# Identity products on TensorE ahead of and between the first transposes of a hybrid encoder layer

## The diff under test

A helper issues matmuls of the 128x128 identity with itself into the first 128 columns of the last of the seven projection banks, and nothing reads them. Thirty-six are issued once the identity has landed, in front of the first transposes, and eight after each of the four groups of first transposes.

```diff
+            def idle_products(count):
+
+                for _ in range(count):
+                    e.matmul(PB[NB - 1][:, 0:128], lhsT=idb[:, :], rhs=idb[:, :], start=True, stop=True)
+
...
             e.wait_ge(d_idb, 16)
+            idle_products(36)
             for q in range(q0[1]):
                 n_transposes(q)
+                idle_products(8)
             for n in range(NALL):
                 i, c = n // 4, n % 4
```

## The program it belongs to

```python
def layer(h, p, ...):
    hn = rmsnorm(h, g_mix)
    proj = hn @ w_in                      # 1024 -> 3072
    hA, bA, cA, zA, vB, zB = split(proj)  # 512 channels each
    yA = bA * conv3(cA * hA) * silu(zA)
    yB = (pooled(vB) @ pool_w) * pool_scale * silu(zB)
    h = h + concat([yA, yB]) @ w_out
    gate = sigmoid(rmsnorm(h, g_ple) @ w_ple_gate)
    h = h + (p @ w_ple) * gate
# then a final rmsnorm
```

## Where the time went without the edit

| | |
|---|---|
| time, median of 3 runs (range) | 672.17 us (670.23 to 672.32) |
| the profiled execution: its own time / its span | 671.75 us / 670.0 us |
| spans of the 8 cores | 667.7 to 670.0 us |
| mean granted TensorE clock of the cores | 0.989 to 0.991 |
| TensorE busy (PE) | 628.5 us, 94% |
| ScalarE, VectorE, GpSimd busy | 351.2, 337.5, 267.8 us |
| DMA engines, mean busy share, 25 to 60 us | 0.94 to 1.03 in each 5 us |

### One profiled run, no edit

The page is one execution under the profiler, slowest core; times in us unless marked ns, Lnnn a source line. Parts: engine busy times, 40 slices in busy tenths (PEclk is TensorE's granted clock), DMA queues, the critical chain, the costliest instruction groups (busy, mean ns, idle before and its releaser), DMA issues.

```text
span 670.0 us, 11095 instructions; the slowest of 8 cores (667.7 to 670.0 us)
## 1 busy us (share of the span) xinstructions
PE 628.5 (94%) x3208; PEld 295.5 (44%) x3208; DVE 337.5 (50%) x586; ACT 351.2 (52%) x590; POOL 267.8 (40%) x334
## 2 busy tenths in 40 slices
PE   1879869999999999999999999999999999999993
PEld 1334644444444444444444444444444444444441
DVE  2377555545444544455544554444444544454554
ACT  4466575545555554555455555555564444444452
POOL 2145433533364236533364325433553326422442
PEclk9999889999999999999999999999999999999998
DMA  8996992734455433545444445633343333232122
GB/s 243 297 327 217 210 312 72 246 85 126 126 158 126 125 89 97 150 123 125 88 149 127 126 126 127 157 105 89 106 127 59 85 78 88 80 110 66 64 94 94
DMA packets 73129, 90.43 MB, mean 135 GB/s; under 512 B 52704, under 2 KB 53728, under 8 KB 73072
## 3 DMA queue, kind: packets, MB, share of 16 engines
q1 hardware_dynamic: 22288, 75.31, 34.5%
q10 hardware_dynamic: 49632, 12.33, 11.5%
q0 software_dynamic: 1152, 2.10, 2.2%
HBM read 62.02 MB, written 17.48 MB: 119 GB/s over the span
## 4 chain that ended last, share of the span: by engine, by line
PE 84%; issue 4%; DVE 4%; DMA 3%; POOL 2%; ACT 2%; DVEq 0%; SPq 0%; POOLq 0%; ACTq 0%
PE PB L426 42%; PE PB L481 17%; PE PB L488 17%; PE PB L496 4%; DMA hbT<-hb 2%; PE PB L438 1%; DMA xn<-xp 1%; PE PB L470 1%; PE TR L445 1%; POOL sA L1127 1%; DVE tA L893 1%; POOL sB L1127 1%; ACT tA L680 0%; DVE tB L925 0%; POOL xo L1148 0%
## 5 line engine op out<-in xcount | busy, mean ns | idle before, releaser
L426 PE MATMUL PB<-hnT,winA 128*128 128x512 bf16 x992 | 225.9, 381 | 3.2 <-ACT winA L713 3.1
L1088 POOL TENSOR_TENSOR st<-st,nh 128x1 f32<-128x1 f32 x99 | 55.9, 564 | 252.9 <-DVE st L807 118.3
L426 PEld LDWEIGHTS PB<-hnT,winA 128*128 128x128 bf16 x992 | 96.8, 98 | 120.7 <-issue 6.9
L488 PE MATMUL PB<-wgb,hbT 128*128 128x512 bf16 x528 | 119.5, 379 | 2.5 <-DVE hbT L832 1.8
L481 PE MATMUL PB<-woutb,yT 128*128 128x512 bf16 x512 | 115.7, 379 | 1.2 <-DVE yT L944 1.2
L426 PE MATMUL PB<-hnT,winB 128*128 128x512 bf16 x512 | 115.7, 379 | 0.0
L1148 POOL TENSOR_TENSOR xo<-xo,th 128x1024 f32<-128x1024 f32 x32 | 75.3, 2353 | 28.3 <-DVE th L846 28.3
L488 PEld LDWEIGHTS PB<-wgb,hbT 128*128 128x128 bf16 x528 | 51.4, 98 | 65.3 <-issue 3.8
L839 DVE TENSOR_TENSOR xo<-PB,xo 128x512 f32<-128x512 f32 x66 | 45.6, 691 | 65.6 <-PE PB L481 65.6
L481 PEld LDWEIGHTS PB<-woutb,yT 128*128 128x128 bf16 x512 | 50.1, 98 | 61.5 <-issue 1.4
L426 PEld LDWEIGHTS PB<-hnT,winB 128*128 128x128 bf16 x512 | 49.8, 98 | 59.5
(11 more groups left out here) (127 smaller groups left out, 610.0 us busy)
## 6 DMA issues: line engine op xcount, KB each, us to landing
xn<-xp SPq DMA_DIRECT2D x32, 512.0 KB, 6.2
xo<-xp SPq DMA_DIRECT2D x32, 512.0 KB, 4.4
yp<-xo SPq DMA_DIRECT2D x31, 512.0 KB, 3.1
xo<-w_in SPq DMA_DIRECT2D x9, 512.0 KB, 10.6
pin<-ppT SPq DMA_DIRECT2D x8, 512.0 KB, 6.2
yT<-w_in SPq DMA_DIRECT2D x6, 512.0 KB, 10.5
woutb<-w_out POOLq DMA_DIRECT2D x8, 256.0 KB, 14.7
th<-w_in SPq DMA_DIRECT2D x3, 512.0 KB, 10.8
```

Source lines behind the costliest of these rows:

```text
L426: mm = e.matmul(dst[:, 0:n], lhsT=wts[:, c, k, r * 128:(r + 1) * 128], rhs=src[:, k, 0:n], start=(k == 0), stop=(k == 7))
L488: mm = e.matmul(b[:, :], lhsT=hbT[:, k, :], rhs=wgb[:, k, hf * 512:(hf + 1) * 512], start=(k == 0), stop=(k == 7))
L1088: e.tensor_tensor(out=col, in0=col, in1=nh[:, :], op=ALU.pow).then_inc(done, 1)
```

## Forecast, written ahead of the run

The first projection was taken to bound the start: 2.8 us from it plus up to 0.4 us for each of two transposes, about 3.5 us, of which 2 us reach the end. Predicted 670.2 us, range 667.8 to 672.6 us.

## On the chip

Run time stayed within half a per cent, down by 0.4%.

The changed kernel takes 668.8 us, median of 7 runs; the kernel before, measured beside it, takes 671.5 us, median of 7. The ratio is 0.996, interval 0.9949 to 0.9971: faster by 2.7 us, between 1.9 and 3.4 us. Single executions in which some cores ran at a lower granted clock throughout (689.41 us here, 747.71 to 796.03 us beside the experiments) are left out of the ratios.

A forecast was written before the change was run, and what follows sets the result against it.

The forecast's parts named there:

- the slow pace was the clock, though the profile said 1.00: First projection and first transposes: slow because TensorE runs at 1.2 GHz instead of 2.4 GHz, despite granted clock 1.00.
- the clock, once raised, holds: Waits between first transposes: if the clock holds, the projection gives back 2.8 us; if it falls again, nothing is gained.
- little or nothing is delayed: Before the projection: 36 products end near 9.9 us, transposes start at 10.25; eight take 0.9 us or less, shortest wait 0.94.
- The sum, about 3.5 us gained at the projection: First projection gives back 2.8 us, transposes on the chain up to 0.4 us each, of which two count.
- Only 2 us of it reach the end: After the first projection: an estimated 2 us are left, carried to the end by TensorE busy without break from 105 us.
- the late landing of the next weights: Next projection, waiting at 36.15 us: its weights land only shortly before conversion, DMA engines nearly full until 60 us.

## Looking back

### Why the prediction was right, and which of its terms were off

**The cause.** The change makes the kernel 2.7 us faster, 668.8 us against 671.5 us, because the first projection runs at 2.4 GHz from its first matmul on, or nearly so. Its 32 matmuls take 7.07 us in the slowest core where they took 9.93 us. What raises the clock in time are the eight products behind each group of first transposes: without the 36 products in front they give 668.35 us. Over the eight cores the projection ends 2.72 us earlier in the mean (28.81 us before, 26.09 us after), and that is the size of the gain. When 50 more products kept the projection's end where it was before, with the clock up all the same, the kernel took 671.66 us, against 671.24 us for the kernel before beside it, and the gain was gone.

**That the slow pace was the clock, though the profile said 1.00.** This was right, and the argument was the pace of equal instructions: 9.93 us for the projection's 32 matmuls and 3.61 us for 16 later ones. Within the 9.93 us the matmuls start 0.43 us apart up to about 25 us and 0.22 us apart from then on. In the kernel with the 50 more products one core's clock was recorded falling and rising early, and there the granted clock reads 0.50 where eight transposes take 1.01 us. Ahead of a core's first such record the column read 1.00 also where the pace was half, so it could not have shown this. The Trainium skill, "TensorE: Matmul & The Clock Gate", section "What's actually happening", says that the array starts throttled and activity releases it; the traces agree, with 0.11 us per product in the first 4.00 us. The same page's section "Seeing it yourself" warns that clock events in a trace can't be fully trusted; whether records were wrong or only missing ahead of the first one, no run here shows.

**That the clock, once raised, holds.** The prediction let the gain depend on whether the clock would hold through the waits between the transposes, and that doubt was justified. With the 36 products alone the kernel took 671.21 us, no gain: in some cores the clock was up for the first transposes and was lost in the waits behind them. With the four groups of eight alone it took 668.35 us. The products between the transposes do the work. With products of 8 columns in place of 128, at the same places, the kernel took 671.27 us, so it isn't the mere issue of early instructions.

**That little or nothing is delayed.** Right, though at half pace eight products took 1.06 us instead of 0.9 us or less. They fill the whole pause then, and in the slowest core the third and the fourth group of transposes start right behind them with no idle time. Yet each starts 1.95 or 1.96 us after the group ahead of it, and the fourth group of the kernel before does so after 1.95 us. In the mean of the cores the projection starts earlier than before, at 18.99 us instead of 19.38 us.

**The sum, about 3.5 us gained at the projection.** Too high: 2.7 us in the mean of the cores, and 3.0 us from the slowest core before (29.44 us) to the slowest core after (26.41 us). The price of the projection was taken from the slowest core, 9.93 us; over the cores of the kernel before it took 8.6 to 9.9 us, 9.4 us in the mean, since the pace changed at another moment in each, and 7.1 us in the mean after. And the transposes gave 0.4 us instead of 0.7 to 0.8 us: in every core at least one of the four groups still ran at half pace, and in three cores, the slowest among them, three or all four did.

**Only 2 us of it reach the end.** This term was mis-sized. I took the late landing of the next weights to eat 1.5 us; it ate nothing in the slowest core and 0.3 to 0.8 us in others. In the kernel before, the next projection waits 1.7 us for its weights in all eight cores. After the change it still waits 1.7 us in three cores, the slowest among them, and starts there as long after the end of the first projection as before, 6.7 us: the conversions stand behind the first projection's own results in the order of ScalarE and VectorE, and moved forward with them. ScalarE begins to convert 3.7 us after the projection's end both before (33.16 us) and after (30.12 us). In the other five cores ScalarE waited another 0.3 to 0.9 us for the weights to land, TensorE's wait grew to between 2.1 and 2.5 us, and 0.3 to 0.8 us of the shift were lost; in two of these the clock also fell in that wait, and the next 16 matmuls took 5.30 us instead of 3.61 us. The slowest core, which sets the time, is not among the five in the recorded execution. ScalarE's conversions and TensorE's wait in the core with the largest loss (the second line: engine, line, releaser: us in total, times, longest):

```profile
31.23 2.58 ACT L720 ACTIVATE winA<-yT,prm_sb 128x512 bf16<-128x512 f32 x4 [0.85 <-DMA yT<-w_in]
PE PB L426 <- ACT winA L720: 2.5, 1, 2.5
```

The two errors, 0.8 us too much at the projection and 1.5 us too much lost behind it, partly cancel: 2.0 us were predicted and 2.7 us measured. That the two lie so close is in part luck. The predicted 670.2 us lies 1.4 us above the measured time; the other 0.7 us is the kernel before, which took 672.17 us in the three runs known then and 671.5 us in seven. The range of 667.8 to 672.6 us was wide enough to hold no gain at all, and of the chances the largest, 0.48, stood on a change within 0.3%; the measured one is 0.4%.

### What to carry to other kernels

Judge TensorE's clock by the pace of equal matmuls at two places, not by the profile's clock column alone, above all before a core's first clock record. If TensorE has to wait for its first operands, what counted here was work in the last pauses ahead of the first long projection (668.35 us with that alone); work far ahead of it was lost in the pauses that followed (671.21 us). A saving at the start reaches the end whole while the steps behind it wait for that engine, and loses what they wait for a transfer (0.3 to 0.8 us in five cores here), so read their wait in every core.

### What the runs showed of the hardware

The clock can be lost in short pauses. In core 5 of the changed kernel the clock was up, and a wait of 1.75 us came. The transposes right behind it were still fast; the next group ran at half pace again, and so did the projection's first matmuls (7.72 us instead of 7.07 us). It isn't lost in every such pause: core 7 waited 1.95 us ahead of its third group, and all that followed stayed at full pace. Core 5:

```profile
13.08 0.61 PE L433 MATMUL PB<-idb 128*128 128x128 bf16 x8
15.45 0.61 PE L450 MATMUL TR<-idb,hn 128*128 128x128 bf16 x8 [1.75 <-DVE hnT L832]
...
17.00 1.01 PE L450 MATMUL TR<-idb,hn 128*128 128x128 bf16 x8 [0.50 <-DVE hnT L832]
17.80 1.06 PE L433 MATMUL PB<-idb 128*128 128x128 bf16 x8
19.06 7.72 PE L443 MATMUL PB<-hnT,winA 128*128 128x512 bf16 x32 [0.20 <-DVE hnT L832]
```

A second place, near 94 us, behaved in a way that I had not expected. After a wait of 2.3 us, 16 matmuls start at half pace. In the recorded execution of the kernel before this was so in all eight cores, and also with the products in front alone and with the narrow products; in the changed kernel five of eight cores kept the full clock there. Two cores of the changed kernel, the slowest one and core 3:

```profile
93.59 5.04 PE L426 MATMUL PB<-hnT,winA 128*128 128x512 bf16 x16
```

```profile
91.66 3.61 PE L426 MATMUL PB<-hnT,winA 128*128 128x512 bf16 x16
```

This doesn't make the gain. In the kernel with 50 more products in the first projection five of eight cores kept the clock there too, at the same 94 to 96 us as in the kernel before, and it took 671.66 us: the slowest core is one of those that lost it. It can add to the gain in a single execution, though. In the changed kernel core 6, whose projection ended latest, came to this place 0.7 us behind the slowest core (94.03 against 93.36 us), kept the clock and ended ahead of it; had it lost the clock too, the slowest span would by my estimate (0.7 us added to the slowest core's end) be shorter by 2.6 us instead of 3.3 us.

Whether the earlier rise makes the clock hold 80 us later is not shown: one execution of each kernel is recorded in detail. In 26 other executions of the kernel before, 23 of 208 readings of a core have a mean granted clock of 0.993 and a mean span of 666.2 us, where the usual 0.990 goes with 668.4 us. So it seems that a core now and then saves a slow stretch without the change too; where, those readings don't say.
